# The layer norm's weight and bias on the kept token rows: sixteen operations of 512 columns issued four products apart, in place of four pairs of 1024 issued sixteen apart

**Profile.** One profiled execution on the slowest core, in us unless ns is written; L12 is line 12 of the kernel. 1 busy time (PEld: TensorE's weight loads), 2 busy tenths in 40 slices (PEclk: granted clock), 3 DMA queues, 4 the chain that ended last, 5 costly groups with the idle time before them and its releaser, 6 DMA issues.

```text
span 3645.7 us, 48869 instructions
## 1 busy us (share of the span) xinstructions
PE 3541.3 (97%) x19264; PEld 2835.4 (78%) x19264; DVE 2049.7 (56%) x3633; ACT 1433.3 (39%) x2222; POOL 170.8 (5%) x277
## 2 busy tenths in 40 slices
PE   8999999999999999999999989999999899989999
PEld 7777677887777766778876867788888788867887
DVE  5756767777756566578886645422222544453333
ACT  3556634442225566344423354321212354542222
POOL 0000000000001000000001200100000221100000
PEclk9999999999999999999999999999999999999999
DMA  4121233335431222434453100112121211112222
GB/s 180 65 82 69 87 133 116 139 117 173 144 123 61 80 76 76 147 115 156 139 190 125 59 12 24 47 47 81 39 83 44 96 53 65 44 56 86 105 96 85
DMA packets 66085, 338.62 MB, mean 93 GB/s; under 512 B 6848, under 2 KB 8384, under 8 KB 40512
## 3 DMA queue, kind: packets, MB, share of 16 engines
q1 hardware_dynamic: 65856, 335.51, 26.3%
HBM read 327.09 MB, written 8.39 MB: 92 GB/s over the span
## 4 chain that ended last, share of the span: by engine, by line
PE 87%; DVE 7%; ACT 4%; issue 1%; POOL 1%; DMA 0%; DVEq 0%; ACTq 0%; POOLq 0%; SPq 0%
PE ps L2011 26%; PE ps L2012 24%; PE ps L2013 24%; PE ps L2000 4%; PE ps L2152 3%; PE ps L2020 3%; DVE wl L2284 1%; DVE tt L2292 1%; ACT wh L2171 1%; DVE hl L2292 1%; PE ps L2027 1%; PE ps L2063 0%; DVE gs L2284 0%; POOL sa L2543 0%; ACT epb L2272 0%
## 5 line engine op out<-in xcount | busy, mean ns | idle before, releaser
L2171 ACT ACTIVATE wh<-raw 128x2048 fp32r<-128x2048 f32 (+4 forms) x279 | 458.0, 1642 | 722.4 <-PE ps L2013 718.2
L2284 DVE TENSOR_TENSOR wl<-raw,wh 128x2048 fp32r<-128x2048 f32 (+4 forms) x279 | 546.1, 1957 | 336.2 <-ACT wh L2171 322.8
L2011 PE MATMUL ps<-hh,wh 128*128 128x512 f32 (+1 forms) x1184 | 430.9, 364 | 13.1 <-DVE hl L2292 9.8
L2012 PE MATMUL ps<-hl,wh 128*128 128x512 f32 (+1 forms) x1184 | 423.3, 358 | 0.0
L2013 PE MATMUL ps<-hh,wl 128*128 128x512 f32 (+1 forms) x1184 | 423.1, 357 | 0.0
L2011 PE MATMUL ps<-xhb,wh 128*128 128x512 f32 x848 | 370.5, 437 | 12.3 <-DVE xlb L2284 11.6
L2012 PE MATMUL ps<-xlb,wh 128*128 128x512 f32 x848 | 336.3, 397 | 0.0
L2013 PE MATMUL ps<-xhb,wl 128*128 128x512 f32 x848 | 336.2, 396 | 0.0
L2011 PE MATMUL ps<-xha,wh 128*128 128x512 f32 x704 | 279.4, 397 | 5.1 <-DVE xla L2284 4.4
L2012 PE MATMUL ps<-xla,wh 128*128 128x512 f32 x704 | 278.7, 396 | 0.0
L2013 PE MATMUL ps<-xha,wl 128*128 128x512 f32 x704 | 278.7, 396 | 0.0
(11 more groups left out here) (326 smaller groups left out, 6815.6 us busy)
## 6 DMA issues: line engine op xcount, KB each, us to landing
raw<-in_wts SPq DMA_DIRECT2D x196, 1024.0 KB, 4.8
lt<-in_wts SPq DMA_DIRECT2D x110, 512.0 KB, 3.5
raw<-in_wts SPq DMA_DIRECT2D x44, 512.0 KB, 3.5
raw<-in_wts SPq DMA_DIRECT2D x28, 448.0 KB, 3.2
x_scratch<-xt SPq DMA_DIRECT2D x3, 2048.0 KB, 10.9
xt<-x_scratch SPq DMA_DIRECT2D x3, 2048.0 KB, 8.4
oe<-in_relb SPq DMA_DIRECT2D x16, 384.0 KB, 3.8
raw<-in_wts SPq DMA_DIRECT2D x4, 768.0 KB, 4.1
```

Source lines behind the costliest of these rows:

```text
L2011: T.matmul(u.out, u.sh, u.mh, start=u.first, stop=False)
L2012: T.matmul(u.out, u.sh, u.ml, start=False, stop=False)
L2171: A.activation(u.h, u.raw, ACT.Copy).then_inc(*act.inc())
L2284: V.tensor_tensor(o_, a, b, op).then_inc(*dve.inc())
```

**Timings so far.**

- median of 3 runs: 3642.54 us (3638.11 to 3643.7)
- the profiled execution, its own time: 3647.64 us
- its span in the profile: 3645.7 us
- granted TensorE clock, mean: 0.988
- TensorE (PE) busy: 3541.3 us, 97% of the span
- VectorE (DVE) busy: 2049.7 us, 56%
- ScalarE (ACT) busy: 1433.3 us, 39%
- share of PE in the chain that ended last: 87% (DVE 7%, ACT 4%)

**Reference program.**

```python
def layer_norm(x, g, b):
    mu = jnp.mean(x, axis=-1, keepdims=True)
    var = jnp.mean(jnp.square(x - mu), axis=-1, keepdims=True)
    return (x - mu) * lax.rsqrt(var + LN_EPS) * g + b

def first_block(x, ...):
    for l in range(DEPTH):                       # DEPTH = 2
        mix = token_mixing(x, w_in[l], ...)
        x = layer_norm(ALPHA * x + mix, ln1_g[l], ln1_b[l])
        ffn = conv_ffn(x, ffn_w_up[l], ...)
        x = layer_norm(ALPHA * x + ffn, ln2_g[l], ln2_b[l])
    return x
```

**Patch.** In place of one queued piece of work per tile of 128 x 1024, which multiplies by the weight and then adds the bias, there are four per tile: multiply columns 0 to 511, multiply columns 512 to 1023, add on 0 to 511, add on 512 to 1023. The first is queued at the same count of products (20) as before; the following ones come every 4 products and not every 16 per tile. The last stands at 20 + 60 = 80 where the last pair stood at 20 + 48 = 68. The store of the rows and the release of the two buffers of weight and bias follow the last piece, as before.

```diff
-                for i in range(4):
-                    def gain(i=i):
-                        u = add("ln_gain", x=XT[:, i, :], g=pg.v[:, 0, :], b=pb_.v[:, 0, :], g_t=pg.w, b_t=pb_.w, came=turned_t[7])
-                        if i == 3:
+                for n in range(16):
+                    def gain(n=n, i=n // 4, by=(pg, pb_)[n // 2 % 2], c=slice(n % 2 * 512, n % 2 * 512 + 512)):
+                        u = add("ln_gain", x=XT[:, i, c], w=by.v[:, 0, c], w_t=by.w, op=ALU.mult if by is pg else ALU.add, came=turned_t[7])
+                        if n == 15:
                             pg.done(DVE(u))
                             pb_.done(DVE(u))
                             add("load", dst=xkeep.rearrange("(i p) n -> p i n", p=P), src=XT[:, :, :], sem=s_xd, free=[DVE(u)])
                             nxd[0] += 1
                             stored[0] = (s_xd, 16 * nxd[0])
-                    later(small, 20 + 16 * i, gain)
+                    later(small, 20 + 4 * n, gain)
...
                 elif kind == "ln_gain":
-                    dve.wait_ge(*u.g_t)
+                    dve.wait_ge(*u.w_t)
                     dve.wait_ge(*at(u.came))
-                    tt(u.x, u.x, u.g, ALU.mult)
-                    dve.wait_ge(*u.b_t)
-                    tt(u.x, u.x, u.b, ALU.add)
+                    tt(u.x, u.x, u.w, u.op)
```

**Forecast.** TensorE was taken to bound the kernel, so only its waits behind VectorE count. Waits of 3.7 + 0.4 us and clock of 3.3 us sum to 7.4 us less; forecast 3635.5 us, range 3629 to 3642.

**After the run.** Run time stayed within half a per cent, down by 0.17%.

| | before | after |
|---|---|---|
| median, 20 runs each | 3641.61 us (3637.78 to 3649.68) | 3636.38 us (3631.23 to 3643.39) |
| ratio after to before | | 0.9983, 95% interval 0.9978 to 0.9989 |
| the profiled execution, its own time | 3647.64 us | 3640.28 us |
| its span | 3645.7 us | 3638.4 us |

The ratio makes the kernel 6.2 us faster (0.0017 x 3641.61), between 4.0 and 8.0 us by its interval; the medians lie 5.2 us apart. It is 0.17% of the time, just inside the 0.2% that the prediction took as the bound between the same and faster.

The account below looks back on a forecast made before the run.

Parts of the forecast that it names:

- the bound between the same and faster: Whole kernel: a gain of 0.2% of the time divides them; chances faster 0.44, the same 0.52, slower 0.04.
- The feed-forward stages give nothing: Feed-forward stages: TensorE has no gap, so about 1 us more VectorE work per layer norm adds nothing to the time.
- The waits: Second layer's token mixing: two rotations end 1.87 us earlier each, 3.7 us together, and a third wait of 0.38 us goes.
- The fourth pair: Second layer's token mixing: the last pair ahead of a rotation leads to no TensorE wait seen.
- The clock: Behind the two long token-mixing waits: granted clock 0.59 for 4 us, 1.6 us lost each; staying up gives 3.3 us.
- That the clock stays up behind short waits: Token-mixing rotations: behind remaining waits of 0.4 and 0.5 us the clock stays up; if it falls, the gain is 4.1 us.
- The way to a slower kernel: Last operation, store and buffer release 12 products (8.4 us) later; a later panel or attention's buffer waiting gives 3651 us; slower 0.04.

**Why the prediction was nearly right, and which terms were off.**

The main cause of the gain is the place of the old pairs in VectorE's order. In the token mixing of the second layer a multiply and an add on 1024 columns, 2.56 us together, stood right ahead of the VectorE part of a rotation. That part ends the use of a single buffer, so ScalarE's copy of the next chunk came late, and TensorE waited 2.29, 2.37 and 0.38 us for it at three rotations. With one operation of 0.69 us in that place the waits are 0.43 and 0.59 us and none. That it is the place and not the size or the number of operations is shown by a kernel that leaves the old pairs whole and queues them two products later, behind the rotation: it takes 3634.93 us against 3643.68 us, ratio 0.9976 (0.9967 to 0.9985), where the change has 0.9983 (0.9978 to 0.9989). Sixteen small operations put four at once in the old places gain nothing (ratio 1.0009, 1.0 to 1.0018).

The forecast of 3635.5 us lies 0.9 us from the measured 3636.38 us, and part of that is luck: it started from 3642.54 us, the median of three runs, where twenty gave 3641.61 us, and it stands 0.4 us above what its own sum gives (3642.5 - 7.4 = 3635.1 us), for which it names no reason. The gain is the better test: 7.4 us by the sum, 6.2 us measured, with an interval of 4.0 to 8.0 us that holds both.

- **The feed-forward stages give nothing.** The prediction read this from 52 us without a gap in TensorE. It holds: after the change the same stretch has no gap, with 1.3 us more VectorE work. The prediction had about 1 us, because it took half of a pair's 2.56 us, 1.28 us, for one operation of 1024 columns; one takes 1.225 us, and 16 x 0.692 - 8 x 1.225 = 1.3 us. A kernel that spreads the operations ahead of the mixing only has the ratio of the whole change, 0.9983 (0.9974 to 0.9992); its interval alone would leave room for a small part elsewhere, the gapless stretches do not.
- **The waits: 3.7 + 0.4 us predicted, 4.0 us measured** ((2.29 + 2.37 + 0.38) - (0.43 + 0.59)). The prediction subtracted the one operation that stays ahead of the rotation, 0.69 us, from the pair's 2.56 us, twice: 1.87 us each. The two long waits fell by 1.86 and 1.78 us; the second pair took 2.48 us and not 2.56. One operation takes 0.692 us for 512 columns and 1.225 us for 1024. The Trainium skill, page "VectorE: DVE Perf Modes", section "The TRN2 errata", gives a float32 `tensor_tensor` of N columns (N + 151) / 0.96 ns, with 691 ns measured for 512 columns; for 1024 that makes 1224 ns, an estimate. The trace agrees with both.
- **The fourth pair was said to cost nothing seen; it cost 0.3 us.** No rotation waited there, but a matmul of the products behind the last rotation did, in the trace before (the timeline of TensorE):

```profile
1062.01 0.39 PE L2011 MATMUL ps<-wh,xhb 128*128 128x256 f32 x1 [0.27 <-DVE dk L2284]
```

  After the change this wait is gone as well. The prediction had looked at the rotations only.
- **The clock: 3.3 us is the term that was sized too surely.** The prediction took it as certain that the granted clock falls to about 0.59 for 4 us behind each of the two long waits, as in the trace before. In the pair of traces this is what went: 8.0 us less in that stretch, of which 4.3 us are waits and 3.3 us clock (0.4 us is not accounted for). But the fall is not certain. A second profile of the kernel before has the same waits (2.29 and 2.38 us) and full clock behind the first; over four profiles with waits of 2.3 to 2.8 us it fell in two of four behind the first wait and in four of four behind the second. At 1.6 us each that is 0.5 x 1.6 + 1.6 = 2.4 us on the average, an estimate from few executions, in place of 3.3 us. It makes the sum 4.0 + 0.3 + 2.4 = 6.7 us; measured are 6.2 us (4.0 to 8.0), an interval that cannot tell 6.7 from 7.4 us. The Trainium skill, page "TensorE: Matmul & The Clock Gate", part 1, says that the gate watches TensorE's activity on a clock of its own that does not start with the kernel, and that the number of slow matmuls at a kernel's start therefore differs from run to run. The two profiles of the kernel before agree in that the same wait, in mid-kernel, met the gate differently; that its own clock is the reason is shown by no run here.
- **That the clock stays up behind short waits** held. It stayed at 1.00 behind every wait at the rotations of 0.36 to 1.12 us that was looked at. Halving what stands ahead of the rotation (1.23 us, waits of 0.99 and 1.12 us) gave the ratio of the whole change, 0.9983.
- **The way to a slower kernel**, that the store and the two buffers are released 12 products later and something waits for that, did not occur. It was priced at 12 products, about 8.4 us later. In the mixing the store (`x_scratch<-xt`, issued by SyncE) was issued 4.8 us earlier than before, the first line being before and the second after:

```profile
1060.58 0.43 SPq L2611 DMA_DIRECT2D x_scratch<-xt  x1
...
1055.74 1.87 SPq L2609 DMA_DIRECT2D x_scratch<-xt  x1
```

  The stretch around it is 8.0 us shorter, so the store came 3.2 us later against the rest, and in the first feed-forward stage 2.4 us later (669.84 for 667.49 us). No new wait of TensorE appears between 996 us and the end of the `dq` and `dk` stretch, nor in the two feed-forward stretches.

The spread of single executions (3637.78 to 3649.68 us before) is larger than the gain. Both traces have other falls of the clock, not all in the same places; but outside the stretch above they do not add to the gain of this pair (the whole spans lie 7.3 us apart, the stretch alone 8.0 us). That these falls make the spread is likely but not shown, and what each of them costs on the average stays open.

**What to carry to other kernels.**

Ask of background work on a busy engine not how large it is but what stands right behind it in that engine's order, and whether another engine waits for that: moving 2.56 us of work two products later gave as much as cutting it into pieces. Where a copy buffer is single, the whole chain until it is free counts (here the low part of the weights, the token rows, three operations of the rotation, the copy). Price a fall of the clock seen in one trace by its frequency over several profiles, not as a fixed part of the wait.

**What the runs showed of the hardware that was not expected.**

Whether the granted clock falls behind an idle stretch of TensorE is not settled by its length alone. In one kernel, idle 2.29 us at the same place, the following pair of matmuls took 2.08 us in one execution (granted clock 0.59 over the next 4 us) and 1.13 us in another (granted clock 1.00). In a second kernel, with four operations of 512 columns at once in the old places, a wait of 2.69 us passed without a fall and one of 2.68 us, in another execution, with one. The two executions of this second kernel ran on two chips, so the chip may play a part; it does not settle it alone, as on one and the same chip the second kernel had the fall behind its first long wait and the first kernel had not. What decides stays open.

Shorter waits do it too. In the token mixing, 110 us further on, the kernel before has the same wait for ScalarE in both of its profiles, 1.75 and 1.74 us; the change does not touch it. The timeline row and the 4 us behind it (the last three columns are granted clock, DMA share, GB/s), first in one execution, then in the other:

```profile
1128.03 1.07 PE L2040 MATMUL ps<-mg,ct 64*64 64x512 f32 x4 [1.75 <-ACT mg L2182]
1128.00:1132.00 4.00, 3.97 (x16) 2.90 (x17) 2.23 (x1) 2.33 (x4) 0.50 (x1) 0.69 0.00 0
...
1125.87 1.08 PE L2040 MATMUL ps<-mg,ct 64*64 64x512 f32 x4 [1.74 <-ACT mg L2182]
1126.00:1130.00 4.00, 4.00 (x22) 2.64 (x21) 2.29 (x1) 2.45 (x5) 1.12 (x1) 1.00 0.00 0
```

The two levels that these rows show are 1.2 and 2.4 GHz: a granted clock of 0.57 to 0.59 is a stretch spent mostly at the lower one, and 0.69 one spent there for over half of it.
